# State-space heads: the position bias of each exponent added in PSUM by VectorE and ScalarE instead of by a TensorE product

**Trace summary.** The page is one execution under the profiler, slowest core; times in us unless marked ns, Lnnn a source line. Parts: engine busy times, 40 slices in busy tenths (PEclk is TensorE's granted clock), DMA queues, the critical chain, the costliest instruction groups (busy, mean ns, idle before and its releaser), DMA issues.

```text
span 2595.2 us, 37635 instructions
## 1 busy us (share of the span) xinstructions
PE 2538.1 (98%) x14236; PEld 2129.0 (82%) x14236; DVE 1509.1 (58%) x2181; ACT 1111.1 (43%) x1674; POOL 1496.5 (58%) x1736
## 2 busy tenths in 40 slices
PE   7999999999999999999999999999999999999997
PEld 3888777678998877778998887999887777999886
DVE  7888667537675058737665047667128656667125
ACT  6323323535344244445344246435234465435234
POOL 1334377557886544138886545988544315988543
PEclk9999999999999999999999999999999999999999
DMA  7112111222323222012323222223222102233221
GB/s 299 72 61 94 52 45 41 81 98 90 106 98 106 97 88 74 33 66 90 106 98 106 95 101 79 104 103 106 97 89 80 66 33 76 105 106 106 98 98 73
DMA packets 63843, 234.59 MB, mean 90 GB/s; under 512 B 7360, under 2 KB 8000, under 8 KB 63168
## 3 DMA queue, kind: packets, MB, share of 16 engines
q1 hardware_dynamic: 61616, 223.06, 24.5%
q10 hardware_dynamic: 2064, 9.26, 0.9%
HBM read 230.00 MB, written 2.10 MB: 89 GB/s over the span
## 4 chain that ended last, share of the span: by engine, by line
PE 49%; issue 25%; POOL 21%; DVE 3%; ACT 1%; DMA 1%; POOLq 0%; SPq 0%; ACTq 0%; DVEq 0%
POOL wlo L495 18%; PE banks L2185 6%; PE banks L2175 6%; PE banks L2176 6%; PE banks L2204 5%; PE banks L2206 5%; PE banks L2205 5%; PE banks L2607 2%; PE banks L2613 2%; PE banks L2608 2%; POOL w_sums L512 1%; PE banks L2727 1%; PE banks L2676 1%; PE banks L2678 1%; PE banks L2677 1%
## 5 line engine op out<-in xcount | busy, mean ns | idle before, releaser
L495 POOL TENSOR_TENSOR wlo<-raw,whi 128x256 fp32r<-128x256 f32 x1168 | 921.1, 823 | 978.0 <-ACT whi L606 977.8
L606 ACT ACTIVATE whi<-raw 128x1024 fp32r<-128x1024 f32 (+1 forms) x396 | 393.6, 999 | 400.1 <-PE banks L2185 252.6
L2175 PE MATMUL banks<-xhi,whi 128*128 128x512 f32 x1088 | 429.2, 395 | 4.4 <-POOL wlo L495 2.3
L2176 PE MATMUL banks<-xhi,wlo 128*128 128x512 f32 x1088 | 423.9, 390 | 0.0
L2185 PE MATMUL banks<-xlo,whi 128*128 128x512 f32 x1120 | 409.3, 393 | 2.2 <-DVE xlo L1274 2.2
L1238 DVE TENSOR_TENSOR sq_sum<-sq_sum,tmp 128x512 f32<-128x512 f32 x52 | 36.8, 708 | 428.4 <-ACT tmp L638 428.4
L2185 PE MATMUL banks<-act_lo,whi 128*128 128x512 f32 x704 | 273.9, 389 | 0.0
L2185 PEld LDWEIGHTS banks<-xlo,whi 128*128 128x128 f32 x1120 | 209.6, 188 | 50.8 <-issue 3.8
L2175 PEld LDWEIGHTS banks<-xhi,whi 128*128 128x128 f32 x1088 | 204.3, 188 | 51.7 <-issue 5.7
L2176 PEld LDWEIGHTS banks<-xhi,wlo 128*128 128x128 f32 x1088 | 204.4, 188 | 43.1 <-issue 1.9
L1988 DVE TENSOR_TENSOR w_sums_lo<-w_sums,w_sums_hi 128x1024 fp32r<-128x1024 f32 x104 | 151.8, 1459 | 108.6 <-ACT w_sums_hi L617 108.6
(11 more groups left out here) (498 smaller groups left out, 6033.3 us busy)
## 6 DMA issues: line engine op xcount, KB each, us to landing
raw<-in_stream SPq DMA_DIRECT2D x396, 512.0 KB, 3.2
ada_raw<-in_stream SPq DMA_DIRECT2D x24, 512.0 KB, 7.0
h<-in_x ACTq DMA_DIRECT2D x2, 2048.0 KB, 9.0
out<-h SPq DMA_DIRECT2D x4, 512.0 KB, 2.6
ctx_raw<-in_ctx ACTq DMA_DIRECT2D x1, 1024.0 KB, 13.8
dft_t<-in_dft_t ACTq DMA_DIRECT2D x1, 1024.0 KB, 4.8
ple_raw<-in_ple ACTq DMA_DIRECT2D x2, 512.0 KB, 3.2
mixpar<-in_mixpar ACTq DMA_DIRECT2D x2, 384.0 KB, 3.9
```

The lines of the kernel that those rows point to most:

```text
L495: piece = pool.tensor_tensor(wlo[:, i, s], raw[:, i, s], whi[:, i, s].bitcast(F32), ALU.subtract)
L606: act.activation(whi[:, u % SLOTS, used], raw[:, u % SLOTS, used], ACT.Copy)\
L2175: pe.matmul(acc[acc_of[t]][:], whi[:, u % SLOTS, i], x_h, start=(k == 0), stop=False, skip_group_check=split)
L2176: pe.matmul(acc[acc_of[t]][:], wlo[:, u % SLOTS, i], x_h, start=False, stop=False, skip_group_check=split)
```

**Old kernel.**

| what | value |
| --- | --- |
| median of the timed executions | 2597.73 us |
| the profiled execution | 2597.01 us |
| its span | 2595.2 us |
| TensorE busy | 2538.1 us (98%) |
| VectorE busy | 1509.1 us (58%) |
| ScalarE busy | 1111.1 us (43%) |
| GpSimd busy | 1496.5 us (58%) |
| granted TensorE clock, mean | 0.997 |

**Computes.**

```python
def segsum(a):
    cum = jnp.cumsum(a, axis=-1)
    diff = cum[..., :, None] - cum[..., None, :]
    ...
    return jnp.where(mask, diff, -jnp.inf)

def ssd_chunked(x, dt, A, B, C, h0):
    ...
    xc = (x * dt[..., None]).reshape(bsz, nc, CHUNK, g, r, p)
    ...
    lmat = jnp.exp(segsum(a))
    cb = jnp.einsum('bclgn,bcsgn->bgcls', cc, bc)
    y_diag = jnp.einsum('bgcls,bgrcls,bcsgrp->bclgrp', cb, lmat, xc)
```

**Modification.** The bias is transposed once, token by partition, into `bias_tok` (four TensorE transposes, one ScalarE copy). The DMA copies and the two operations that built `bias_rows` go, and so does the second product of each direction in `rows`. VectorE adds the forward bias in place in PSUM (one 128x512 operation per head), ScalarE the backward bias (four 128x128 operations per head), and `select` waits for both. On VectorE `select` now stands at the end of the slot, behind the norm tiles and low parts of that slot; on ScalarE `head_bias(v + 1)` stands ahead of `head(v + 1)`.

```diff
-                act.wait_ge(*after("dt_step", ("dt_bias", 0)))
-                for b in range(DT_ROWS // 16):
-                    for e in range(2):
-                        act.dma_start(bias_pieces[e::2, b], dt[3][16 * b:16 * b + 16, 0:SEQ].rearrange("r (i f) -> r i f", f=P))\
-                            .then_inc(ld["masks"], 16)
                 for n in range(2 * GROUPS):
                     g, d = divmod(n, 2)
-                    if n == 6:
-                        act.wait_ge(ld["masks"], 16 * (1 + 2 * (DT_ROWS // 16)))
-                        act.activation(bias_rows[:, :, :], bias_pieces[:, :, :], ACT.Copy).then_inc(*done("dt_act", "bias"))
                     act.wait_ge(*after("state", n))
                     act.activation(h0[d][:, g * GC:(g + 1) * GC], bank[4 + n % 4][:, 0:GC], ACT.Copy).then_inc(*done("h0", n))
                 for v in range(-6, HEADS):
                     g, j = divmod(v + 6, 6)
+                    if v == -2:
+                        act.wait_ge(*after("dt_turned", 1))
+                        act.activation(bias_tok[:, :, :], bank[5][:, 0:4 * 64].rearrange("p (i r) -> p i r", r=64), ACT.Copy)\
+                            .then_inc(*done("dt_act", "bias"))
                     if g < GROUPS and j == 0:
...
                     if v == 0:
-                        act.wait_ge(*after("dt_step", ("dt_rows", 0)))
                         act.dma_start(pos[:].bitcast(I32), a["positions"].broadcast_to([P, SEQ])).then_inc(ld["pos"], 16)
+                    if -1 <= v < HEADS - 1:
+                        head_bias(v + 1)
                     if v >= 17 and v < HEADS - 1:
                         head(v + 1)
                     if v in SQUARE_SLOTS:
...
+            def head_bias(hd):
+
+                act.wait_ge(*after("ssd_rows", hd))
+                if hd == 0:
+                    act.wait_ge(*after("dt_act", "bias"))
+                for i in range(4):
+                    s = slice(i * P, (i + 1) * P)
+                    biased = act.activation(bank[6][:, s], bank[6][:, s], ACT.Identity,
+                                            bias=bias_tok[:, i, HEADS + hd:HEADS + hd + 1])
+                biased.then_inc(*done("ssd_back", hd))
...
-                v.wait_ge(*after("dt_act", "bias"))
-                v.scalar_tensor_tensor(bias_rows[:, :, :], bias_rows[:, :, :].bitcast(F32), table[:, C_LOW:C_LOW + 1],
-                                       bias_pieces[:, :, :], ALU.mult, ALU.add).then_inc(*done("dt_step", ("dt_rows", 0)))
                 v.wait_ge(*after("h0", 2 * GROUPS - 1))
                 for s in range(-6, HEADS):
                     g, j = divmod(s + 6, 6)
@@ -1720,12 +1723,14 @@
                         for t in LOW_SLOTS[s]:
                             mix1_low_part(t)
                     if -1 <= s < HEADS - 1:
-                        select(s + 1)
+                        forward_bias(s + 1)
                     for t in NORM_SLOTS.get(s, ()):
                         norm_tile(t)
                     if s > 18:
                         for t in LOW_SLOTS.get(s, ()):
                             mix1_low_part(t)
+                    if -1 <= s < HEADS - 1:
+                        select(s + 1)
...
+            def forward_bias(hd):
+
+                if hd == 0:
+                    v.wait_ge(*after("dt_act", "bias"))
+                v.wait_ge(*after("ssd_rows", hd))
+                rows = bank[4 + hd % 2].rearrange("p (i f) -> p i f", f=P)
+                v.tensor_tensor(rows, rows, bias_tok[:, :, hd:hd + 1].broadcast_to([P, 4, P]), ALU.add)\
+                    .then_inc(*done("ssd_forward", hd))
+
             def select(hd):
-                v.wait_ge(*after("ssd_rows", hd))
+                v.wait_ge(*after("ssd_forward", hd))
+                v.wait_ge(*after("ssd_back", hd))
                 v.copy_predicated(bank[4 + hd % 2].rearrange("p (i f) -> p i f", f=P),
...
                     for d, b in enumerate((4 + hd % 2, 6)):
                         r = d * HEADS + hd
                         one_row = ident2[:, r:r + 1].broadcast_to([P, P])
-                        pe.matmul(bank[b], one_row, cum_rows[:], start=True, stop=False)
-                        c = r % 16 * 4
-                        mm = pe.matmul(bank[b].rearrange("p (i f) -> p i f", f=P), bias_rows[:, r // 16],
-                                       pairs[:, c:c + 4].unsqueeze(2).broadcast_to([P, 4, P]), start=False, stop=True)
+                        mm = pe.matmul(bank[b], one_row, cum_rows[:], start=True, stop=True)
                     mm.then_inc(*done("ssd_rows", hd))
+
+                def turn_bias():
+
+                    pe.wait_ge(*after("dt_step", ("dt_bias", 0)))
+                    pe.wait_ge(*after("h0", 5))
+                    for i in range(4):
+                        mm = pe.transpose(bank[5][:, i * 64:(i + 1) * 64], dt[3][0:64, i * P:(i + 1) * P], ident[0:64, 0:64])
+                    mm.then_inc(*done("dt_turned", 1))
 
...
+                    if v == -3:
+                        turn_bias()
```

More of the change, by code:

```diff
@@ L264, in build @@
         ident2 = at("ident2", CONST + 4640, [64], F32R)
-        pairs = at("pairs", CONST + 13 * KB + 1536, [64], F32R)
         masks_f = at("masks_f", DYN + 28 * KB, [len(LEVELS) + 1, P])
@@ L356, in build @@
         cum_rows = at("cum_rows", 46 * KB, [SEQ], F32R)
-        bias_rows = at("bias_rows", CONST + 13 * KB, [DT_ROWS // 16, P], F32R)
-        bias_pieces = at("bias_pieces", DYN + 86 * KB, [DT_ROWS // 16, P])
+        bias_tok = at("bias_tok", CONST + 13 * KB, [4, 64])
         states = at("states", CONST + 7 * KB, [2, GC])
@@ L1838, in step_sizes @@
                 v.tensor_tensor(ident2[:], ident[:, 0:64], ident[:, 64:P], ALU.add)
-                v.tensor_tensor(pairs[:], ident[:, 0:P:2], ident[:, 1:P:2], ALU.add)
                 v.wait_ge(*after("dt_act", "cum"))
@@ L2685, in rows @@
                         pe.wait_ge(*after("dt_step", ("cum_rows", 0)))
-                        pe.wait_ge(*after("dt_step", ("dt_rows", 0)))
                         pe.wait_ge(*after("h0", 2 * GROUPS - 1))
```

**Forecast.** The prediction took TensorE to set the pace while projection products run beside the heads (busy 39.67 of 40.00 us). Its terms, 8 less 0.4, less 1, less some 4 to 5, gave about 3 us faster: 2595 us, range 2589 to 2600.

**After the run.** The kernel needs nearly the same time, 0.5% more.

The changed kernel took 2611.15 us (4 executions, 2608.99 to 2612.98), the kernel before 2597.22 us (4 executions, 2596.14 to 2598.71). The ratio is 1.005, with a 95% interval of 1.0038 to 1.0063: the change costs about 14 us. The profiled execution has a span of 2608.6 us against 2595.2, with TensorE busy 2534.1 us (97%), VectorE 1524.5, ScalarE 1135.7, GpSimd 1493.4.

What follows compares the result with a forecast made beforehand.

Steps and rivals of the forecast that it cites:

- 36 products, 8 us, should come straight off the path.: Full slots of heads 0 to 17: TensorE sets the pace, so removing 36 bias products of 0.22 us gains 8 us.
- In slots of 6 us this hides, but for perhaps 1 us in all: Longer way to each exponential hides in 6 us slots, except about 1 us where shorter `rows` uncovers VectorE's states addition.
- The short slots from head 18 on: From head 18, `select` behind norm tiles and ScalarE's bias behind Silu make the last head pair about 5 us later.
- the 12 products swallowed: The 12 products removed from head 18 on, 2.7 us, gain nothing because the waits there swallow them.
- The sum: Whole kernel: 8 less 0.4, less 1, less some 4 to 5, so about 3 us faster, 2595 us.
- The 0.4 us for the preparation: Preparation of the bias: the four added TensorE transposes give back about 0.4 us, an estimate.
- The way to the other side, 2604 us: ScalarE's 0.36 us pieces stall every slot; front keeps half its gain, tail loses 10 us; slower by over 0.2%: 0.10.
- The prices of the operations: Per head: VectorE's addition about 0.69 us, like the in-place PSUM copy; ScalarE's four pieces estimated at 1.0 us.
- Waits behind a late `select`: From head 18, `select` stands behind two norm tiles, 2.86 us; shared bank 6 makes the next `rows` wait for it.

**Why the prediction was wrong.**

The prediction said about 3 us faster, 2595 us; the kernel took 2611.15 us against 2597.22 before. **The main cause of the loss is the two additions**, VectorE's of the forward bias and ScalarE's of the backward one. With both left out and all else of the change kept, the kernel took 2599.84 us; with them in, 2611.15: 11.3 us, or 13.0 us if each is taken against its own runs of the kernel before. Each alone costs most of that (VectorE's 6.8, ScalarE's 9.1 us).

The traces show where. A slot is the time from the start of one head's `rows`, the TensorE products that write its exponents, to that of the next. The nine slots in which VectorE also carries the chunk states took 68.7 us with the additions and 64.0 without: 4.7 us. The last stretch, from head 18 to the first product with the late mixer tiles, took 41.2 us and 35.5: 5.7 us. In the first VectorE had almost no idle time to give; in the second the slots are short, and the next `rows` waits until the longer way is done. The gain that should have paid for this was 3.6 us: with only the second products gone, and VectorE's order as before, the kernel took 2594.51 us against 2598.06.

Point by point:

- *"36 products, 8 us, should come straight off the path."* This step failed first. It read TensorE's pace from a window of 40 us (380 to 420), in which TensorE was busy 39.67 us and VectorE only 24.73. The mean hid a stretch from 390 to 406 us with VectorE busy 14.59 of 16.00 us, beside a TensorE at 16.00; ahead of the window lay another, 352 to 369 us, with 16.02 of 17.00 beside 16.62. The nine slots that carry chunk states took 63.3 us before and 63.1 with the products gone: no gain at all. The nine others of heads 0 to 17 took 51.1 and 47.2: 3.9 us for 18 products, or 0.22 us each, the price that the prediction had read. In that trace the last stretch gained 1.9 us more, and the part behind it gave 3.2 us back.
- *"In slots of 6 us this hides, but for perhaps 1 us in all", said of the additions.* This step failed too, and for the same reason. In the carrying slots VectorE had almost no idle time for another 0.69 us per head, and each addition pushed back `y_part` and `states`, VectorE's operations on the chunk states that TensorE's products wait for and that wait for no exponent themselves. These slots grew from 63.3 to 68.7 us, and TensorE's wait for `y_part` from 0.6 to 6.4 us. With VectorE's addition alone they took 67.8 us, with ScalarE's alone 66.2, with neither 64.0. The prediction did count a small loss here, where a shorter `rows` no longer covers the addition to the states (that wait grew from 0.8 to 2.6 us), and overlooked the rest.
- *The short slots from head 18 on, 5 us later and the 12 products swallowed.* The mechanism was right and the size too small. ScalarE's bias of head 20 stood behind the Silu and its table loads, from 479.17 to 483.24 us, as forecast, and the next `rows` waited for it. But the stretch to the late mixer tiles grew by 8.5 us, from 32.7 to 41.2. With ScalarE's pieces alone it was 40.3 us, with VectorE's alone 36.9, with neither 35.5, and with neither and `select` ahead of the norm tiles 30.8.
- *The sum.* Its terms, 8 less 0.4, less 1, less 4 to 5, leave 1.6 to 2.6 us, not quite the 3 that it names. That is small beside the miss. The 0.4 us for the preparation, an estimate, was fair: head 0's `rows` began 1.6 us later, of which 1.1 us were there before the changed part.
- *The way to the other side, 2604 us.* ScalarE's pieces at 0.36 us each were to stall every slot behind its other work and cost the tail 10 us. The tail, at 8.5 us, came near that, and a loss of over 0.2%, which had a chance of 0.10, is what happened. But the first 18 slots, which were to keep half of their gain, lost 2 us, and it named ScalarE alone. With ScalarE's pieces left out and VectorE's addition kept, the kernel still took 2606.63 us.
- *The prices of the operations.* Right: four pieces on ScalarE took 1.10 us (1.0 estimated), VectorE's addition 0.69 us (0.69). What was wrong is where there was room for them. The Trainium skill, "VectorE: DVE Perf Modes", section on the TRN2 errata, gives ScalarE a fixed part per instruction beside the part per element, and gives an fp32 tensor_tensor add (N+151)/0.96 ns, which is 691 ns for 512 elements. The trace agrees: 693 ns in PSUM, and four pieces that together take 1.10 us where one pass over the same 512 columns takes 0.60.
- *Waits behind a late `select`.* `select`, VectorE's copy of the backward exponents over the forward ones, stood behind 2.86 us of norm tiles ahead of head 19, and the prediction placed a loss there. Without additions the order does cost 4 to 5 us (2599.84 against 2594.51). With the additions in, `select` moved back ahead of the norm tiles took 2612.36 us, against 2611.15: nothing won. Its trace shows why. The slot of head 19 fell from 5.8 to 4.0 us, but in the next slot `select` held VectorE idle for 3.73 us until ScalarE's bias was done, the low parts behind it came late, TensorE waited 5.75 us for them, and the slot grew from 7.7 to 13.1 us.

The clock adds a part that is known only roughly. In the changed kernel the granted clock was 0.92 of full in 480 to 500 us and 0.83 in 500 to 520, so parts of both ran at the 1.2 GHz level; in the kernel before it was at the 2.4 GHz level throughout. TensorE had waited 1.6 us just ahead of the first fall, and the second came in its longest wait in this stage, 4.7 us. The Trainium skill, "TensorE: Matmul & The Clock Gate", Part 1, says that this clock has two states and that an idle array is put in the lower; the falls here came with such waits, which agrees. What the falls cost can be estimated from the rows. In the first, the next `rows` (485.22 us) waited for `select` (484.47 to 485.17) in any case, so slower products cost nothing that shows. Behind the second, the way from the last pair's output products to the first product with the late mixer tiles took 4.4 us against 3.2 before: about 1.2 of the 8.5 us. Most of the rest is waits: those of TensorE in this stretch grew from 4.0 to 10.8 us. No kernel here waits as long without the clock falling, so this stays an estimate.

How much of the 11.3 us is engine time, and how much the longer way to each exponential, stays open too. The same number of operations, done where no exponent waits for them, took 2607.26 us, 7.4 us above the kernel without additions. But their interval overlaps that of the changed kernel, and VectorE was busy 22.6 us with them against 16.6 us.

**What to carry to other kernels.**

Before work is moved from TensorE to another engine, cut the stage into windows as short as its slots and look for those where the receiving engine is also full. There the move gains nothing on one side and costs its whole price on the other, even where the mean of the stage says half idle. And count, per slot, what the result has to queue behind on an in-order engine: 1.1 us of ScalarE work behind 4.1 us of Silu and table loads is a 5 us step in the chain. The same holds for an operation that waits: `select`, put ahead of work that was ready, held that work back for 3.7 us.

**What the runs showed of the hardware.**

- Removing 18 products of 128x512 shortened full slots by 3.9 us, 0.22 us each; removing 18 more in slots where VectorE was equally full shortened them by 0.2 us in all.
- Two costs on one chain did not add up: 6.8 and 9.1 us alone, 11.3 us together; a third, the late place of `select`, cost 4 to 5 us alone, while beside the others its move won 1.8 us in one slot and lost 5.4 in the next.
- ScalarE's pieces of 128x128 with a bias from SBUF took 344 ns in place in PSUM and 390 ns from SBUF to SBUF. The Trainium skill, "VectorE: DVE Perf Modes", section on the TRN2 errata, gives ScalarE 52 cycles of 1.2 GHz more with an SBUF source than with a PSUM source, 43 ns (for output to SBUF). The 46 ns here are near it, though these pieces also wrote to different memories.
- An addition of VectorE from SBUF to SBUF, 684 ns in the median of 24, took 1.5 us or more five times and 2655 ns once; in place in PSUM, the 24 additions lay between 685 and 700 ns.
- The granted clock fell to its lower level at the end of the stage in the changed kernel, amid waits of up to 4.7 us. It did not there in the kernel before, nor in the one with only the second products gone; the longest wait of both in the stage was 1.5 us. It did in the one with both additions left out and `select` late, whose longest wait was 3.5 us.
